# Two more gate blocks of the first merge moved into the last delta head, with the merge's blocks in a new order

## The chip, the cores and the metric
The kernel runs on one core of a Trainium2 chip. The metric is the device time of one launch in microseconds; the median of several executions is given. Engines are named as in the profile: PE (TensorE matmuls), PEld (its weight loads), DVE (VectorE), ACT (ScalarE), POOL (GpSimd) and SP (SyncE, here only a DMA queue).

## What is computed
Two layers over 640 tokens (512 latent, 128 context; the kernel takes both groups together), model width 1024. In each layer four mixers A to D of width 512 read one projection of the normed input, and a merge joins them:

```python
proj = h @ w_in                                  # columns of mixers A, B, C, D and their gate paths
ya, s_fin = gdn_branch(...)                      # A: gated delta rule, 4 heads, both directions, chunks of 64
yb, yc, yd = hyena_branch(...), nat(...), diff_attn(...)
br = einsum('blkw,kwd->blkd', stack([ya, yb, yc, yd]), w_branch)
gates = sigmoid(h @ w_merge + b_merge).reshape(b, l, 4, D_MODEL)
y = sum(gates * br, axis=2) @ w_out
x = x + gate * rmsnorm(y, g_post)
```

Inside one head of A, each chunk of 64 tokens needs the inverse of a unit lower triangular matrix (`triangular_solve`); then a scan goes over the chunks with a state of 128 x 128.

## The kernel before
Activations lie with channels on partitions, 640 tokens along the free axis, in two halves of 320. Every wide product is computed from rounded high and low parts: w_hi times h_hi, w_hi times h_lo, w_lo times h_hi (`product`, L734 onwards). A **block** is 128 output channels: 8 k-tiles x 3 products x 2 halves = 48 matmuls. `eighths` issues a block one k-tile at a time (6 matmuls), so that it can be strewn between other work. Weights arrive one 512 KB block at a time by SP (`stream`) in two `raw` slots; ACT casts the high part (`split_hi`), DVE takes the rounding difference (`split_lo`), each into two slots. Block n may be cast when block n - 2 is through PE. Each of the three is done in the order written for its engine; semaphores (`hi_ready`, `lo_ready`, `block_done`, `proj_taken`) hold the engines together. A finished block lies in one of two PSUM buffers (`psum_a`) until it is taken.

Mixer A has 16 blocks in four heads (four each), then a merge of 12: for each of four pairs two gate blocks and one branch block, which is A's output of four heads times w_branch for 256 channels. The merge multiplies the sigmoid of a gate (ACT) with a branch product (DVE) into `merged`. The other three mixers are followed by merges of the same kind that add.

A head of A runs in two parts. `A_levels` inverts the triangular matrices by doubling in seven levels: for levels 1 to 6 PE makes products q, ACT copies them negated, PE makes products d, DVE updates X and Y by masks, and the next q reads these. `fill(first, end)` puts eighths of the next head's blocks between those steps, 24 in heads 0 to 2. `A_scan` goes over five steps, with eighths between them in heads 0 and 1 (and the next head's preparation in heads 0 to 2). The last head has no next head: gate blocks 0 and 1 of the merge (blocks 16 and 17) are its fill, six eighths in the levels by the table `A_GATES`, ten in the scan by `last_part`. Also in the scan of the last head stand two small products, two sines and DVE's argument steps for mixer B's filters. POOL prepares decay masks and Rv for the head in the buffer that gates use later (`gram` is a view of `gate_sg`); its last step, the clearing of `o_tm`, gives `A_rest`.

In merge(0), PE starts the first branch block with three of the four heads while the last head's output is normed, puts five eighths of the next gate block ahead of the rest, and then goes on pair by pair: branch block, two gate blocks, and behind each of the first three pairs products for modulation vectors that are needed later (`mod_products`, with weights loaded by POOL).

Of the kernel before, what the change touches and what calls it, by code (L numbers as in the profile page):

```python
# [44 lines left out]
def program(nc, I, O):  # L45
# [3 lines left out]
    with ctx:  # L49
# [201 lines left out]
        A_tmv = a.take(3 * TILES, 128)  # L251
        kqn = a.take(2, TILES, 128)
# [20 lines left out]
        A_GATES = {0: (0, 3), 14: (3, 4), 18: (4, 5), 22: (5, 6)}  # L273
# [124 lines left out]
        def _(sp):  # L398
# [11 lines left out]
            for layer in range(DEPTH):  # L410
# [314 lines left out]
        def _(pe):  # L725
# [40 lines left out]
            for layer in range(DEPTH):  # L766
# [348 lines left out]
                for h in range(HEADS):  # L1115
# [14 lines left out]
                    last_part(6, 7)  # L1130
                    for n, (mid, after) in enumerate(((((0, 1), 1, 1), ((2, 3), 1, 2)), (((4,), 2, 2), ((5,), 2, 2)),
                                                      (((6,), 2, 3), ((7,), 3, 4)), (((), 4, 5), ((8, 9, 10), 5, 6)),
                                                      (((11, 12), 6, 7), ((13,), 7, 8)))):
                        def between():
                            if h == HEADS - 1 and n == 0:
                                for i in (2, 3):
                                    pe.wait_ge(layer_in2[i].sem, layer_in2[i].at(layer, 1))
                                held(pe)
                                hidden(0, 0)
                            if h == HEADS - 1 and n == 3:  # L1140
                                pe.wait_ge(hid_sin.sem, hid_sin.at(layer, 1))
# [5 lines left out]
                        if h == HEADS - 1 and n == 0:  # L1147
                            pe.wait_ge(A_ox.sem, A_ox.at(layer, h))
                        A_scan(h, n, between)
                        part(*after)  # L1150
                        if n < 4:
                            last_part(8 + 2 * n, 9 + 2 * n)

                def merge(b, y_sig):
                    pe.wait_ge(y_sig.sem, y_sig.at(layer, HEADS - 1))

                    def pair(i, q, ahead=True):
# [8 lines left out]
                        if first:  # L1166
                            pe.wait_ge(merged_step.sem, merged_step.at(layer, step))
                            if b == 0:
                                pe.wait_ge(A_su.sem, A_su.at(layer, 5 * HEADS))
                            product(q, y_hi, y_lo, HEADS, HEADS, M[:, 1024:2048], range(HEADS - 1))  # L1170
                            if b == 0:
                                next_gate = project(layer, n + 3, p + 2, q + 1, 0, KT)
                                for e in range(2):
                                    next_gate(e)
                                A_out(HEADS - 1, M)
                                for e in range(2, 5):
                                    next_gate(e)
# [9 lines left out]
                        if ahead:  # L1187
                            if first and b == 0:
                                for e in range(5, KT):
                                    next_gate(e)  # L1190
                            else:
                                project(layer, n + 3, p + 2, q + 1, 0)
# [11 lines left out]
                merge(0, A_y)  # L1204
# [327 lines left out]
        def _(act):  # L1532
# [21 lines left out]
            for layer in range(DEPTH):  # L1554
# [154 lines left out]
                ab = lambda i: ab_s[:, 40 * i:40 * i + 40]  # L1709
                A_take(0, 0)  # L1710
# [27 lines left out]
                for h in range(HEADS):  # L1738
# [24 lines left out]
                    for n, units in enumerate(((), (0, 1, 2, 3), (4, 5), (6, 7), (8, 9, 10))):  # L1763
# [12 lines left out]
                def merge(b):  # L1776
                    def pair(i, q, end):
                        n = i * 6 + (base(b) + HEADS * UNIT + 3 * q)
                        step = i * 4 + (8 * b + 2 * q)
                        for s in range(2):  # L1780
                            if b == 0 and s and not (i or q):
                                act.wait_ge(block_done.sem, block_done.at(layer, base(0) + 18))
                                A_hi(19)
# [6 lines left out]
                        if b == 0 and not (i or q):  # L1790
                            sine(layer, 1)
# [9 lines left out]
                merge(0)  # L1801
# [275 lines left out]
        def _(dve):  # L2077
# [68 lines left out]
            for layer in range(DEPTH):  # L2146
# [261 lines left out]
                for h in range(HEADS):  # L2408
# [16 lines left out]
                    if more:  # L2425
                        A_lo(4 * h + 7)
# [7 lines left out]
                    if more:  # L2434
                        A_lo(4 * h + 8)
                        A_lo(4 * h + 9)
                    dve.wait_ge(A_rest.sem, A_rest.at(layer, h + 1))
                    for n in range(5):
                        A_step(h, n)
                        if not more:  # L2440
                            if n in (0, 3):
# [3 lines left out]
                                else:  # L2445
                                    A_lo(18)
# [12 lines left out]
                A_lo(19)  # L2459
# [12 lines left out]
                def merge(b):  # L2472

                    def pair(i, q, ahead=True):
# [7 lines left out]
                        for s in range(2):  # L2482
# [10 lines left out]
                            if b == 0:  # L2493
                                last = mul(halves(out), halves(gate_sg[:, s, :]), br)
                            else:
                                fence()
                                mul(halves(tmp640[:, :]), halves(gate_sg[:, s, :]), br)
                                fence()
                                last = add(out, out, tmp640[:, :])
                            last.then_inc(merged_step.sem, merged_step.step)  # L2500
# [8 lines left out]
                    for j in range(4):  # L2509
                        pair(j // 2, j % 2, b < 3 or j < 3)  # L2510
                        if b == 0 and j == 2:
                            dve.wait_ge(hid_sin.sem, hid_sin.at(layer, 2))
                            dve.wait_ge(layer_in2[4].sem, layer_in2[4].at(layer, 1))
                            dve.wait_ge(B_const.sem, B_const.at(layer, 11))
                            V.scalar_tensor_tensor(dec_abs, dec_abs, -1.0, dec_abs, ALU.mult, ALU.max)
                            for im in range(2):
                                for odd in range(2):
                                    V.tensor_scalar(Fi_t[im][:, :, odd, 0:128], Fi_raw[:, :, im, :].rearrange("p a (c x) -> p a x c", x=2)[:, :, odd, :],
                                                    -1.0, None, ALU.mult)
                            V.memset(Fi_t[0][:, :, 0, 128:129], 2.0 / 768)  # L2520
                            V.memset(Fi_t[0][:, :, 1, 128:129], 0.0)
                            for x in (z1, w_b):
                                V.memset(x[:, SAMPLE:SAMPLE + 1], 0.0)
                            above, below = hid_t[:, 257:512], hid_t[:, 1:256]
                            for i, op in enumerate((ALU.add, ALU.subtract)):
                                tt(hid_eo[0:65, 2 * i, :], above[:, 0:255:2], below[:, ::-1][:, 0:255:2], op)
                                tt(hid_eo[0:65, 2 * i + 1, 0:127], above[:, 1:255:2], below[:, ::-1][:, 1:255:2], op)
                                last = V.tensor_scalar(hid_eo[0:65, 2 * i + 1, 127:128], hid_t[:, 0:1], 1.0 - 2 * i, None, ALU.mult)
                            last.then_inc(dec_ready_l.sem, dec_ready_l.step)

                merge(0)


# [470 lines left out]
```

## Time and profile before
| | us |
|---|---|
| median of 3 executions | 2548.55 |
| lowest, highest | 2547.03, 2548.59 |
| profiled execution | 2547.58 |
| its span on the core | 2546.0 |

The profile is of one execution. Its page gives the busy time of each engine, the chain that ended last, the costliest groups of instructions and the DMA issues. Other views of the trace list instructions in order of time (a bracket is the idle time of that engine before the row, and what ended it), or the busy time of each engine in a stretch with the granted clock of PE (1.00 is full speed). L1542 (ACT copies and casts), L2096 (DVE two-operand steps) and L731 (PE matmuls) are lines of helpers, so tiles tell more than lines. Tile `proj` is psum_a, `mix` is the other PSUM tensor M, `area` the shared working memory.

The last head of A runs from about 302 to 361 us in layer 0 and from 1566 to 1627 us in layer 1. Its levels begin with the products at 305.41 and 1569.32 us.

### The profile page before, as it was taken

To read this page: it belongs to the slowest core of one execution; us is meant where nothing else is said; L and a number is where in the kernel's file an instruction comes from. 1 tells how busy PE (TensorE), PEld (TensorE's weight loads), DVE (VectorE), ACT (ScalarE), POOL (GpSimd) and SP (SyncE) were. 2 spreads that over 40 slices of the span, in tenths; PEclk is the share of its full clock that TensorE was granted. 3 is DMA by queue.
4 is the path that set the end of the run, shared out by engine and by line. 5 is a ranking of instruction groups with operands and counts; after the bars stand their busy time and mean duration, and the time that the engine had idled before them with its cause. 6 is when DMAs were issued, how large, how long until landed. Compare 5 with 4: busy or idle time off the path is not lost. (4 is left out here: it accounts for less than half of the span.)

```text
span 2546.0 us, 56136 instructions
## 1 busy us (share of the span) xinstructions
PE 2450.6 (96%) x23072; PEld 2336.7 (92%) x23072; DVE 1340.0 (53%) x2343; ACT 990.6 (39%) x1909; POOL 321.6 (13%) x398
## 2 busy tenths in 40 slices
PE   6999899999999999999989998999999999999998
PEld 5889889999999999989978887899999999999898
DVE  5566652677433434663555666427773343356644
ACT  4555532333234424542355455323332443254422
POOL 1322210000011101110003222100000010012000
PEclk9999999999999999999989999999999999999999
DMA  7111013111234323214221110231113333222122
GB/s 268 45 31 39 31 50 134 42 43 51 101 110 101 87 100 98 65 55 146 92 75 37 39 36 26 75 117 34 51 51 93 86 83 86 79 69 77 54 105 84
DMA packets 55734, 193.86 MB, mean 76 GB/s; under 512 B 9080, under 2 KB 9246, under 8 KB 55376
## 3 DMA queue, kind: packets, MB, share of 16 engines
q1 hardware_dynamic: 40352, 147.34, 17.3%
q0 software_dynamic: 15152, 43.24, 6.3%
q8 instruction: 170, 2.79, 0.5%
q14 instruction: 60, 0.49, 0.1%
HBM read 177.97 MB, written 8.39 MB: 73 GB/s over the span
## 5 line engine op out<-in xcount | busy, mean ns | idle before, releaser
L731 PE MATMUL proj<-h_hi,w_hi 128*128 128x320 f32 x3072 | 740.6, 321 | 7.4 <-DVE h_lo L2096 3.9
L731 PE MATMUL proj<-h_lo,w_hi 128*128 128x320 f32 x3072 | 705.2, 310 | 0.0
L731 PE MATMUL proj<-h_hi,w_lo 128*128 128x320 f32 x3072 | 699.4, 310 | 1.1 <-issue 1.1
L2096 DVE TENSOR_TENSOR w_lo<-raw,w_hi 128x1024 fp32r<-128x1024 f32 x232 | 288.9, 1246 | 521.0 <-ACT w_hi L1542 520.8
L731 PEld LDWEIGHTS proj<-h_hi,w_hi 128*128 128x128 f32 x3072 | 507.0, 189 | 22.4 <-issue 8.0
L731 PEld LDWEIGHTS proj<-h_lo,w_hi 128*128 128x128 f32 x3072 | 517.3, 189 | 0.0
L731 PEld LDWEIGHTS proj<-h_hi,w_lo 128*128 128x128 f32 x3072 | 514.2, 188 | 1.3 <-issue 1.3
L731 PE MATMUL mix<-area 64*64 64x64 f32 (+6 forms) x8176 | 472.2, 237 | 25.7 <-DVE area L2313 12.1
L731 PEld LDWEIGHTS mix<-area 64*64 64x64 f32 (+4 forms) x8176 | 406.5, 140 | 75.0 <-issue 33.9
L1542 ACT ACTIVATE w_hi<-raw 128x1024 fp32r<-128x1024 f32 x232 | 245.8, 1060 | 584.7 <-PE proj L731 382.1
L1542 ACT ACTIVATE area<-mix 128x256 f32<-128x256 f32 (+8 forms) x462 | 189.3, 433 | 626.9 <-PE mix L731 505.1
L2096 DVE TENSOR_TENSOR area<-area 128x512 f32<-128x512 f32 (+6 forms) x236 | 161.7, 717 | 37.3 <-ACT merged L2018 16.8
L494 POOL TENSOR_TENSOR stat<-stat,neg_half 128x5 f32<-128x5 f32 (+2 forms) x40 | 50.6, 1265 | 772.2 <-DVE stat L2274 330.3
L734 PE MATMUL mix<-ident,area 128*128 128x128 f32 x748 | 118.4, 277 | 10.9 <-DVE area L2096 3.6
L1542 ACT ACTIVATE area<-proj 128x128 f32<-128x128 f32 (+8 forms) x248 | 80.7, 391 | 123.5 <-PE proj L731 114.2
L731 PE MATMUL mix<-y_hi,w_hi 128*128 128x320 f32 x512 | 120.7, 317 | 3.0 <-DVE merged L2096 1.7
L731 PE MATMUL mix<-y_hi,w_lo 128*128 128x320 f32 x512 | 116.6, 309 | 0.0
L731 PE MATMUL mix<-y_lo,w_hi 128*128 128x320 f32 x512 | 116.6, 309 | 0.0
L734 PEld LDWEIGHTS mix<-ident,area 128*128 128x128 f32 x748 | 87.0, 141 | 23.0 <-ACT area L1542 8.7
L731 PEld LDWEIGHTS mix<-y_hi,w_hi 128*128 128x128 f32 x512 | 84.1, 188 | 8.1 <-issue 5.2
L2096 DVE TENSOR_TENSOR area<-area,mix 128x384 f32<-128x384 f32 (+3 forms) x112 | 46.7, 456 | 77.2 <-ACT area L1542 77.2
L731 PEld LDWEIGHTS mix<-y_hi,w_lo 128*128 128x128 f32 x512 | 85.6, 188 | 0.0
(299 smaller groups left out, 2659.0 us busy)
## 6 DMA issues: line engine op xcount, KB each, us to landing
raw<-in_w_in SPq DMA_DIRECT2D x128, 512.0 KB, 3.5
raw<-in_w_mb SPq DMA_DIRECT2D x96, 512.0 KB, 3.5
raw<-in_w_mod POOLq DMA_DIRECT2D x32, 512.0 KB, 4.7
area<-in_bias POOLq DMA_DIRECT2D x64, 128.0 KB, 4.6
raw<-in_w_out SPq DMA_DIRECT2D x16, 512.0 KB, 3.5
out_x<-area SPq DMA_DIRECT2D x10, 512.0 KB, 2.6
merged<-in_w_mod SPq DMA_DIRECT2D x8, 512.0 KB, 11.5
area<-area POOLq DMA_DIRECT2D x64, 64.0 KB, 2.0
```

The source lines that it names most:

```text
L494: P.tensor_tensor(stat[:, at:at + cols], stat[:, at:at + cols], neg_half[:, 0:cols], ALU.pow).then_inc(done_sig.sem, done_sig.step)
L731: return T.matmul(out, l, r, start=start, stop=stop)
L734: return T.transpose(out, src, ident[:, :])
L1542: return A.activation(out, x, ACT.Copy, scale=scale)
L2096: return V.tensor_tensor(out, a_, b_, op)
```

## The change
Four gate blocks (16 to 19) instead of two are issued in the last head, 22 eighths in the levels and 10 in the scan. The merge's blocks are streamed in the order gates 0, 1, 2, 3, branch 0, gates 4, 5, branch 1, gate 6, branch 2, gate 7, branch 3; PE's merge(0), now `join`, follows that order. ACT takes the sigmoids of gates 0 to 3 within the last head, and casts the blocks there; gates 2 and 3 lie in `gate_alt`, memory of the head's transposed inputs (`A_tmv`) that is no longer read. DVE takes the rounding differences of those blocks. `merge` keeps its form for the other three mixers, and DVE's preparation of mixer B's constants goes into a function of its own (`B_prepared`), called after the third pair as before.

```diff
+        gate_alt = view(area, 2, NT, at=a.at - 2 * NT)
...
-        A_GATES = {0: (0, 3), 14: (3, 4), 18: (4, 5), 22: (5, 6)}
+        JOIN_ORDER = (0, 1, 3, 4, 2, 6, 7, 5, 9, 8, 10, 11)
+        JOIN_BRANCH = (20, 23, 25, 27)
+        JOIN_AHEAD = ((21, 22), (24,), (26,), (28, 29))
```

SP:

```diff
-                        stream(base(b) + HEADS * UNIT + j, j, I["w_mb"][layer, b, j, :, :])
+                        stream(base(b) + HEADS * UNIT + j, j, I["w_mb"][layer, b, j if b else JOIN_ORDER[j], :, :])
```

PE:

```diff
                     def fill(first, end):
-                        if h == HEADS - 1 and first in A_GATES:
-                            eighths(0, 16, *A_GATES[first])
-                        if h < HEADS - 1 and first < end:
-                            if first <= 8 < end and h:
-                                eighths(0, 4 * h + 5, first, 8)
-                                pe.wait_ge(A_ox.sem, A_ox.at(layer, h))
-                                first = 8
-                            eighths(0, 4 * h + 5, first, end)
+                        u0 = 4 * h + 5 if h < HEADS - 1 else 4 * HEADS
+                        if h == HEADS - 1:
+                            end = min(end, 22)
+                        if first <= 8 < end and h:
+                            eighths(0, u0, first, 8)
+                            pe.wait_ge(A_ox.sem, A_ox.at(layer, h))
+                            first = 8
+                        eighths(0, u0, first, end)
...
-                    last_part(6, 7)
+                    last_part(22, 23)
...
-                            last_part(7 + 2 * n, 8 + 2 * n)
+                            last_part(23 + 2 * n, 24 + 2 * n)
...
-                            last_part(8 + 2 * n, 9 + 2 * n)
+                            last_part(24 + 2 * n, 25 + 2 * n)
...
+                def join():
+                    for j, n in enumerate(JOIN_BRANCH):
+                        p = HEADS * UNIT + (4, 6, 7, 8)[j]
...
+                        for i, u in enumerate(JOIN_AHEAD[j]):
+                            if j or i:
+                                project(layer, u, p + i, u, p + i)
+                            else:
+                                for e in range(5, KT):
+                                    next_gate(e)
```

ACT:

```diff
+                def join_gate(g):
+                    act.wait_ge(block_done.sem, block_done.at(layer, (17, 18, 19, 20, 22, 23, 25, 27)[g]))
+                    if g >= 4:
+                        act.wait_ge(merged_step.sem, merged_step.at(layer, g - 3))
+                    elif g == 0:
+                        act.wait_ge(A_rest.sem, A_rest.at(layer, HEADS))
+                    slot = (gate_alt if g & 2 else gate_sg)[:, g % 2, :]
+                    taken(A.activation(halves(slot), banks(psum_a[g % 2]), ACT.Sigmoid,
+                                       bias=vecs[:, layer, V_BMERGE + g:V_BMERGE + g + 1]))
...
                         if more and lv == 3:
                             A_take(h + 1, 1)
                             A_hi(4 * h + 7)
+                        if not more and lv == 2:
+                            join_gate(0)
+                            A_hi(18)
                     A_level(h, 5)
+                    if not more:
+                        join_gate(1)
+                        A_hi(19)
                     A_level(h, 6)
...
+                        if not more and n == 1:
+                            join_gate(2)
+                            A_hi(20)
                         if not more and n == 2:
                             sine(layer, 0)
-                            act.wait_ge(block_done.sem, block_done.at(layer, base(0) + 17))
-                            A_hi(18)
+                        if not more and n == 4:
+                            join_gate(3)
+                            A_hi(21)
```

DVE:

```diff
                     update(h, 3)
-                    if more:
-                        A_lo(4 * h + 7)
+                    A_lo(4 * h + 7 if more else 18)
...
                     if more:
                         A_lo(4 * h + 8)
                         A_lo(4 * h + 9)
+                    else:
+                        A_lo(19)
...
-                                    A_lo(18)
+                                    A_lo(20)
...
-                A_lo(19)
+                A_lo(21)
```

## Rows read from the trace of the kernel before
**Rows 1.** The page, part 1: busy us, share of the span, instructions.

```profile
PE 2450.6 (96%) x23072; PEld 2336.7 (92%) x23072; DVE 1340.0 (53%) x2343; ACT 990.6 (39%) x1909; POOL 321.6 (13%) x398
```

**Rows 2.** Busy us of PE, PEld, DVE, ACT, POOL; clock, DMA, GB/s: the first merges.

```profile
374.73:438.14 63.41, 63.41 (x506) 62.02 (x505) 19.15 (x35) 17.95 (x21) 6.49 (x12) 1.00 0.45 150
1640.17:1703.00 62.83, 62.83 (x503) 61.44 (x502) 19.14 (x35) 17.95 (x21) 6.49 (x12) 1.00 0.45 151
```

**Rows 3.** PE, layer 0, last head's levels: start, us, instructions, [idle before <- releaser].

```profile
303.10 0.46 PE L731 MATMUL proj<-h_hi,w_hi 128*128 128x320 f32 x2
...
303.98 0.46 PE L731 MATMUL proj<-h_hi,w_hi 128*128 128x320 f32 x2
...
305.41 1.38 PE L731 MATMUL mix<-ident,area 64*64 64x64 f32 x40 [0.38 <-ACT area L1542]
...
308.10 3.93 PE L731 MATMUL mix<-area 64*64 64x64 f32 x120 [1.31 <-DVE area L2313]
...
319.14 4.70 PE L731 MATMUL mix<-area 64*64 64x64 f32 x140 [2.59 <-DVE area L2313]
...
324.20 3.13 PE L731 MATMUL mix<-area 64*64 64x64 f32 x100 [0.36 <-DVE area L2313]
...
329.42 0.84 PE L731 MATMUL mix<-area 32*32 32x32 f32 x60 [0.40 <-ACT area L1542]
...
331.67 0.80 PE L731 MATMUL mix<-area 64*64 64x64 f32 x20 [0.34 <-DVE area L2305]
...
333.64 0.80 PE L731 MATMUL mix<-area 64*64 64x64 f32 x20 [1.17 <-ACT area L1542]
...
335.53 2.05 PE L731 MATMUL mix<-area,merged 128*128 128x128 f32 x16
```

**Rows 4.** The same in layer 1.

```profile
1583.03 6.06 PE L731 MATMUL mix<-area 64*64 64x64 f32 x140 [2.58 <-DVE area L2313]
```

**Rows 5.** PE in order of time, levels of the third head, layers 0 and 1.

```profile
237.55 1.38 PE L731 MATMUL mix<-ident,area 64*64 64x64 f32 x40 [0.38 <-ACT area L1542]
...
248.14 0.91 PE L731 MATMUL mix<-area 32*32 32x32 f32 x80
...
250.05 1.58 PE L731 MATMUL mix<-area 32*32 32x32 f32 x160
...
254.38 1.20 PE L731 MATMUL mix<-area 64*64 64x64 f32 x34 [0.41 <-issue]
...
278.27 1.94 PE L731 MATMUL mix<-area,merged 128*128 128x128 f32 x16
...
1515.69 0.53 PE L731 MATMUL mix<-area 32*32 32x32 f32 x38 [0.82 <-issue]
```

**Rows 6.** Busy time and granted clock in a stretch of layer 1's last head.

```profile
1582.00:1586.00 4.00, 2.97 (x65) 2.83 (x67) 1.77 (x5) 1.47 (x5) 0.04 (x1) 0.77 0.01 4
```

**Rows 7.** ACT and POOL in order of time, last head and first merge, layer 0.

```profile
314.42 1.56 ACT L1681 ACTIVATE merged<-area,ab_s 128x128 f32<-128x128 f32 x5
...
317.53 0.62 POOL L600 MEMSET merged<- 128x640 f32 x1
...
349.45 0.39 ACT L1542 ACTIVATE area<-mix 128x256 f32<-128x256 f32 x1 [3.60 <-PE mix L731]
...
359.07 1.28 ACT L1786 ACT_TABLE_LOAD   x1
...
360.37 0.79 ACT L1786 ACTIVATE gate_sg<-proj,vecs 128x640 f32<-128x640 f32 x1
...
384.90 1.06 ACT L1542 ACTIVATE w_hi<-raw 128x1024 fp32r<-128x1024 f32 x1 [6.21 <-DMA raw<-in_w_mb]
```

**Rows 8.** The page, parts 5 and 6: casts, differences, loads.

```profile
L2096 DVE TENSOR_TENSOR w_lo<-raw,w_hi 128x1024 fp32r<-128x1024 f32 x232 | 288.9, 1246 | 521.0 <-ACT w_hi L1542 520.8
...
L1542 ACT ACTIVATE w_hi<-raw 128x1024 fp32r<-128x1024 f32 x232 | 245.8, 1060 | 584.7 <-PE proj L731 382.1
...
raw<-in_w_mod POOLq DMA_DIRECT2D x32, 512.0 KB, 4.7
```

More of the change, by code:

```diff
@@ L1144, in between @@
                             part(*mid)
-                            last_part(7 + 2 * n, 8 + 2 * n)
-                        if h == HEADS - 1 and n == 0:
-                            pe.wait_ge(A_ox.sem, A_ox.at(layer, h))
+                            last_part(23 + 2 * n, 24 + 2 * n)
                         A_scan(h, n, between)
@@ L1167, in pair @@
                             pe.wait_ge(merged_step.sem, merged_step.at(layer, step))
-                            if b == 0:
-                                pe.wait_ge(A_su.sem, A_su.at(layer, 5 * HEADS))
                             product(q, y_hi, y_lo, HEADS, HEADS, M[:, 1024:2048], range(HEADS - 1))
[L1171 to L1177, printed above, removed]
                             pe.wait_ge(y_sig.sem, y_sig.at(layer, HEADS))
@@ L1187, in pair @@
                         if ahead:
[L1188 to L1192, printed above, removed]
+                            project(layer, n + 3, p + 2, q + 1, 0)
                             project(layer, n + 4, p + 3, q + 2, 1)
@@ L1207, in B_filters @@
+                join()
                 def B_filters(h):
@@ L1780, in pair @@
                         for s in range(2):
-                            if b == 0 and s and not (i or q):
-                                act.wait_ge(block_done.sem, block_done.at(layer, base(0) + 18))
-                                A_hi(19)
                             act.wait_ge(block_done.sem, block_done.at(layer, n + s + 1))
@@ L1789, in pair @@
                             split_hi(layer, n + j, q + j)
-                        if b == 0 and not (i or q):
-                            sine(layer, 1)
                         later = later_pair(layer, b, 2 * i + q)
@@ L1799, in merge, with join_rows @@
                         pair(j // 2, j % 2, (7 if j < 3 else 6) if b < 3 else (7 if j < 3 else 5))
-                merge(0)
+                def join_rows(j):
+                    later = later_pair(layer, 0, j)
+                    if later is not None:
+                        rows_out(KT + later, mod_rows_later)
+                A_hi(22)
+                sine(layer, 1)
+                join_gate(4)
+                A_hi(23)
+                join_gate(5)
+                A_hi(24)
+                join_rows(0)
+                A_hi(25)
+                join_gate(6)
+                A_hi(26)
+                join_rows(1)
+                A_hi(27)
+                join_gate(7)
+                A_hi(28)
+                join_rows(2)
+                A_hi(29)
+                A_hi(30)
                 def B_hi(u):
@@ L2492, in pair @@
                             br, out = banks(M, 1024 * s), merged[:, i * 4 + (2 * q + s), :]
[L2493 to L2500, printed above, removed]
+                            fence()
+                            mul(halves(tmp640[:, :]), halves(gate_sg[:, s, :]), br)
+                            fence()
+                            add(out, out, tmp640[:, :]).then_inc(merged_step.sem, merged_step.step)
                             if not ahead:
@@ L2510, in merge @@
                         pair(j // 2, j % 2, b < 3 or j < 3)
[L2511 to L2529, printed above, removed]
@@ L2531, in _, with B_prepared @@
-                merge(0)
+                def B_prepared():
+                    dve.wait_ge(hid_sin.sem, hid_sin.at(layer, 2))
+                    dve.wait_ge(layer_in2[4].sem, layer_in2[4].at(layer, 1))
+                    dve.wait_ge(B_const.sem, B_const.at(layer, 11))
+                    V.scalar_tensor_tensor(dec_abs, dec_abs, -1.0, dec_abs, ALU.mult, ALU.max)
+                    for im in range(2):
+                        for odd in range(2):
+                            V.tensor_scalar(Fi_t[im][:, :, odd, 0:128], Fi_raw[:, :, im, :].rearrange("p a (c x) -> p a x c", x=2)[:, :, odd, :],
+                                            -1.0, None, ALU.mult)
+                    V.memset(Fi_t[0][:, :, 0, 128:129], 2.0 / 768)
+                    V.memset(Fi_t[0][:, :, 1, 128:129], 0.0)
+                    for x in (z1, w_b):
+                        V.memset(x[:, SAMPLE:SAMPLE + 1], 0.0)
+                    above, below = hid_t[:, 257:512], hid_t[:, 1:256]
+                    for i, op in enumerate((ALU.add, ALU.subtract)):
+                        tt(hid_eo[0:65, 2 * i, :], above[:, 0:255:2], below[:, ::-1][:, 0:255:2], op)
+                        tt(hid_eo[0:65, 2 * i + 1, 0:127], above[:, 1:255:2], below[:, ::-1][:, 1:255:2], op)
+                        last = V.tensor_scalar(hid_eo[0:65, 2 * i + 1, 127:128], hid_t[:, 0:1], 1.0 - 2 * i, None, ALU.mult)
+                    last.then_inc(dec_ready_l.sem, dec_ready_l.step)
@@ new lines, in joined @@
+                def joined(j):
+                    later = later_pair(layer, 0, j - 1) if j else None
+                    for s in range(2):
+                        if s == 0:
+                            dve.wait_ge(br_mm.sem, br_mm.at(layer, j + 1))
+                        else:
+                            dve.wait_ge(block_done.sem, block_done.at(layer, JOIN_BRANCH[j] + 1))
+                        dve.wait_ge(proj_taken.sem, proj_taken.at(layer, HEADS * UNIT + 2 * j + s + 1))
+                        if s and later is not None:
+                            of, m = later_blocks(later)
+                            dve.wait_ge(mod_sel.sem, mod_sel.at(0, KT + later + 1))
+                            mod_sums(mods[:, of, m:m + 2, :], mod_rows_later, vecs[:, of, V_BMOD + m:V_BMOD + m + 2])
+                        gates = (gate_alt if j % 2 else gate_sg)[:, s, :]
+                        mul(halves(merged[:, 2 * j + s, :]), halves(gates), banks(M, 1024 * s)).then_inc(merged_step.sem, merged_step.step)
@@ L2534, in _ @@
+                joined(0)
+                A_lo(22)
+                A_lo(23)
+                A_lo(24)
+                joined(1)
+                A_lo(25)
+                A_lo(26)
+                joined(2)
+                A_lo(27)
+                B_prepared()
+                A_lo(28)
+                joined(3)
+                A_lo(29)
+                A_lo(30)
+                A_lo(31)
                 parts = ((slice(0, SAMPLE), slice(0, SAMPLE)), (slice(SAMPLE, NT), slice(SAMPLE + 1, SP1)))
```

30 lines of the change are left out of this document (29 added, 1 removed).

## The prediction

> **What bounds the kernel now.** I read the shares of busy time first [rows 1]: TensorE (PE) is busy for 2450.6 of 2546.0 us. So time can go only where PE works less or waits less. The change gives PE no matmul less; it moves some. The second view is therefore the busy time of the two first merges, from which work is taken [rows 2]: between the end of the first branch product and the end of the last, PE is busy for 63.41 of 63.41 us in layer 0 and 62.83 of 62.83 us in layer 1. What is taken out there shortens the span one for one. The third view is PE in order of time through the levels of the last delta head, where the work goes [rows 3, 4]. The reader should look at the brackets, each a wait before the row. In layer 0 the waits are 0.38, 1.31, 2.59, 0.36, 0.40, 0.34 and 1.17 us, together 6.55 us in the 30 us that the levels take. Layer 1 has the same seven, together 6.72 us, of which one is shown. They end with DVE's masked updates or ACT's copies, that is with the chain product, copy, product, update of each level, and no eighth of a gate block stands beside most of them. The same levels of the head before, which has 24 eighths in them, show hardly a wait [rows 5].
>
> **What is taken from the merge.** One eighth is six matmuls, 0.88 us from start to start (303.10 to 303.98, [rows 3]). Of eight gate blocks, two were issued in the last head (16 eighths) and now four are. Per layer 16 x 0.88 = 14.1 us leave the merge, where PE has no wait [rows 2], so 28.2 us leave in all. Branch products, their number and the two blocks of the next branch at the end stay.
>
> **What is added to the last head.** The scan takes 10 eighths before and after; only their numbers change (6 to 15 become 22 to 31). So the 16 go into the levels: 6 there become 22. If none found a wait to fill, they would cost the 14.1 us that the merge gives back, and the sum would be zero. What is won is the idle time that they fill, less what the hand-overs cost.
>
> Idle time left. Before the first products of the levels PE had three eighths and then waited 0.38 us for ACT; it now has two, so the wait is 0.38 + 0.88 = 1.26 us. After the last products the sixth eighth stood beside DVE's two copies; now the last fill is empty (its end is cut to 22), so that wait is open: the last products start at 333.64 and take 0.80 us, the next work starts at 335.53 [rows 3], 1.09 us. All other waits have one to three eighths ahead of them. The longest, 2.59 us before the products of level 3, gets (5,7), (7,8) and (8,10), five eighths or 4.4 us. Left are 1.26 + 1.09 = 2.35 us a layer.
>
> Hand-overs. In the third head the levels run from 237.55 to 278.27, 40.72 us [rows 5]. Less a wait of 0.41 us and 22 eighths (19.36 us), 20.95 us are the levels' own. In the last head they run from 305.41 to 335.53, 30.12 us [rows 3]; less three eighths (2.64 us) and the six waits inside (6.17 us) 21.31 us. One level of the last head works in halves where the other heads use quarters: 120 products in 3.93 us [rows 3] against 0.91 + 1.58 us [rows 5], 1.44 us more, which this change leaves alone. So 21.31 - 1.44 = 19.87 us stand against 20.95, and ten more groups of eighths cost 1.08 us. The changed head has nine more than before: I take 1.0 us a layer, from 0 (the difference is something else) to 1.5.
>
> Clock. In layer 1 the granted clock falls to 0.77 in a 4 us stretch [rows 6], which is time spent at the lower level of 1.2 GHz in place of 2.4, just after the wait of 2.58 us [rows 4]. There 140 products take 6.06 us, against 4.70 us in layer 0 at the full clock [rows 3], 1.36 us more. With the wait filled I expect the full clock; if it falls nevertheless, the 1.36 us stay.
>
> Sum. Layer 0: 6.55 - 2.35 - 1.0 = 3.2 us. Layer 1: 6.72 - 2.35 - 1.0 + 1.36 = 4.7 us. Together 7.9 us. The levels of the third head show one short wait for nothing visible in each layer, 0.41 and 0.82 us [rows 5]. Last heads may get the same, 0 to 1.2 us, and I take 0.6. So 7.3 us.
>
> **Moved steps and their queues.** ACT. The sigmoid of the first gate block now stands after level 2's five key copies and ahead of level 3's copy, with a table load and a weight cast. The keys end at 314.42 + 1.56 = 315.98 us now [rows 7]. With five eighths ahead (4.4 us, of which 1.31 us fills a wait) and 0.3 us of hand-overs, 3.4 us in all, they end near 319.4. The sigmoid also waits for POOL's last clearing, which ends at 317.53 + 0.62 = 318.2 us [rows 7] and hangs on an early DVE step that does not move. Load 1.28, sigmoid 0.79 [rows 7] and cast 1.06 us [rows 8] end near 322.5. The first half of level 3's products comes near 323.5: PE is through with level 2 at 319.14 - 2.59 = 316.55 us now [rows 3], to which come 3.4 us, three eighths (2.6 us), 0.2 us of hand-overs and 0.7 us, half of the 1.38 us of such products [rows 5]. The slack is 1.0 us; behind the sigmoid stands level 3's copy, and behind that PE. The cost is zero, and 1 us for each us of delay beyond the slack. The table load is one more per layer, since sigmoids now stand on both sides of the first sine of the filters; the sine itself stays where it is.
>
> What a table switch costs decides part of that slack. After its load at 359.07 us the sigmoid starts at 360.37, 1.30 us later [rows 7]. The Trainium skill, ScalarE: Activation LUTs, section "What ACT_TABLE_LOAD costs", counts 1.28 us for the load and 1.38 us for a drain with every switch. By that, ACT would be 0.4 us late in each layer and the gain 0.8 us smaller; the row shows no drain, and I go by the row.
>
> The second sigmoid and cast (1.85 us) stand ahead of ACT's copies for the last level. PE has (17,18), the middle products and (18,20) after it: covered. The third follows the second scan step and the fourth the last; steps come 4 us apart (3.60 us of waiting and 0.39 us of copy [rows 7]) and the pair takes 1.85 us: covered. DVE's three extra rounding differences take 1.25 us each [rows 8], beside level 3's products, the products ahead of the scan, and the scan. All other heads have the same two in their levels and three convolutions more. SP's loads follow the casts, so four blocks come in the last head, where the DMA engines are hardly busy (0.01 in [rows 6]). In the first merge order and distance of loads stay. There ACT once waited for a load, until 384.90 us [rows 7]. The block that takes that place (unit 24) is needed after three eighths, a gate block and a branch block (48 matmuls each, as eight eighths), at 374.73 + 2.6 + 7.0 + 7.0 = 391.4 us at the earliest; cast and difference take 2.3 us, so 4.2 us are left. POOL's loads of modulation weights follow their products, now 14 us apart in place of 21; one lands in 4.7 us [rows 8]. DVE's preparation for the next mixer stands ahead of the block that is needed 7 us later: covered.
>
> **Rivals.**
> A, the gain is too small to be seen. The clock falls again in layer 1 (1.36 us), hand-overs cost 1.5 us a layer (1.0 more), all the visible "issue" waits come (0.6 more), and ACT overdraws its slack by 0.4 us in each layer. That takes 3.8 us from 7.3 and leaves 3.5: 2545.0 us. For it speaks that PE, being in order, delays the chain by each eighth that stands between product and copy where there was no wait. Against it, the third head, which shows all that at once, is what the sum rests on. One of these alone changes little.
> B, slower. ACT is in order and the first sigmoid waits for POOL. If POOL's clearing came late, level 3's copy, PE and all levels would stand, one us for one. It decides from 320.7 us, where the load ends, plus 1.0 us of slack. To be slower by 0.2% it must cost 7.3 + 5.1 = 12.4 us, 6.2 us a layer, a clearing near 328 us, and 2554 us in all. The trace has 318.2 us, ten earlier, and POOL's inputs do not move: unlikely.
> C, more is won. If the two waits left open are filled by what follows and hand-overs cost nothing, the gain nears 7.9 + 4.7 + 2.0 = 14.6 us; half of it between is 11 us, 2537.5 us. Nothing in the trace points to it, since the order on PE is fixed.
> D, the change does not do what it says: the eighths are there but the merge waits for weights in their place. ACT stood 6.21 us for the one late load [rows 7]; if PE stood half of that to all of it in each merge, 6.2 to 12.4 us would go, which gives 2547.5 to 2553.7 us. Against it, PE has no wait there now [rows 2], and each block still has the 7 us of the one before it.
>
> **How the numbers follow.** The profiled execution took 2547.58 us with its span of 2546.0; the median is 2548.55. From the profiled span I expect about 2538.7; from the median 2548.55 - 7.3 = 2541.25 us. Bounds: no hand-over cost and no issue wait give 7.3 + 2.0 + 0.6 = 9.9 us (2538.65); A gives 2545.0. Chances: the forecast 0.70, A 0.14, B 0.05, C 0.05, D 0.06. About 0.2%, 5.1 us, is what a measurement of this kernel can tell from no change. The forecast is beyond it nearly always, and C always; A is within, D by two thirds. So faster 0.75, same 0.18, slower 0.07. The range goes from 2537.5, half way to the best case, to 2545.5, just past A.
>
> **What would show it.** The two first merges should be 14.1 us shorter with PE still without waits. The levels of the last head should last about 41 us between first products and the products after the last level, with two waits over 1 us (before the first products and after the last) and no clock under 1.00 in layer 1. ACT's first sigmoid should end ahead of the copy of level 3, with none of PE's waits there ended by ACT. Wrong would be a wait at level 3 ended by ACT, a wait for w_hi or w_lo in the merge, or levels of 44 us or more.

## The result, and the profile after

| | us |
|---|---|
| before, median of 8 executions | 2544.82 (2540.57 to 2548.59) |
| changed, median of 8 executions | 2535.53 (2533.15 to 2538.34) |
| ratio | 0.9964, 95% interval 0.9955 to 0.9972 |
| changed, profiled execution | 2533.15, span 2531.6 |

The change makes the kernel 9.3 us faster (the interval of the ratio means 7.1 to 11.5 us). The forecast was a gain of 7.3 us, which lies inside that interval, and a time of 2541.25 us; the measured time lies under the low end of the range, 2537.5. Of the 5.72 us between 2541.25 and 2535.53, 3.73 are the starting level (2548.55 was the median of three executions, 2544.82 is that of eight) and 2.0 are a gain larger than forecast.

The page of the changed kernel, part 1, beside [rows 1]. PE has the same 23072 matmuls and is busy for 2.7 us less, in a span 14.4 us shorter; ACT has two table loads more.

```profile
PE 2447.9 (97%) x23072; PEld 2332.2 (92%) x23072; DVE 1339.8 (53%) x2343; ACT 991.8 (39%) x1911; POOL 320.9 (13%) x398
```

The changed kernel in stretches: busy us of PE, PEld, DVE, ACT and POOL, clock, DMA share, GB/s. The first two rows are the first merges and answer to [rows 2]. The next two go in each layer from the first eighth of the last head to the first products of the next mixer, and the fifth covers what lies between those two.

```profile
383.42:432.75 49.33, 49.33 (x411) 47.95 (x410) 17.05 (x33) 14.28 (x17) 6.45 (x12) 1.00 0.52 171
1640.02:1689.35 49.33, 49.33 (x411) 47.95 (x410) 17.05 (x33) 14.28 (x17) 6.48 (x12) 1.00 0.52 171
300.20:446.83 146.63, 142.47 (x1563) 134.55 (x1561) 66.72 (x127) 47.34 (x80) 23.37 (x27) 1.00 0.26 86
1556.80:1703.43 146.63, 142.45 (x1563) 134.52 (x1562) 66.72 (x127) 47.34 (x80) 23.35 (x27) 1.00 0.26 86
446.83:1556.80 1109.97, 1080.36 (x10042) 1033.40 (x10041) 598.75 (x1036) 450.39 (x887) 140.01 (x175) 1.00 0.24 74
```

The kernel before, in the same stretches between the same products.

```profile
302.04:452.23 150.19, 141.58 (x1563) 134.51 (x1562) 66.83 (x127) 46.28 (x79) 23.63 (x27) 1.00 0.26 84
1565.94:1717.66 151.72, 142.94 (x1562) 135.98 (x1561) 66.84 (x127) 46.27 (x79) 23.61 (x27) 0.99 0.25 83
452.23:1565.94 1113.71, 1083.49 (x10042) 1036.41 (x10041) 598.75 (x1036) 450.97 (x887) 140.03 (x175) 0.99 0.24 74
```

The reader should see three things. The merge of layer 0 is 14.08 us shorter (63.41 in [rows 2], 49.33 now) and PE still has no wait in it. The same holds for layer 1: its row in [rows 2] ends three matmuls early (503 for 506), and up to 1703.58 it takes 63.41 us too. The two stretches that the change touches are 3.56 and 5.09 us shorter, 8.65 us in all. The other 5.8 us of the 14.4 lie elsewhere: 3.74 between the layers, 1.84 ahead of the first stretch (302.04 against 300.20), and 0.17 at the end. The experiments test whether those belong to the change.

The levels of the changed kernel's last head, PE in order of time, beside [rows 3, 4]; the last two rows are layer 1.

```profile
300.20 0.64 PE L734 MATMUL proj<-h_hi,w_hi 128*128 128x320 f32 x2
...
303.57 1.38 PE L734 MATMUL mix<-ident,area 64*64 64x64 f32 x40 [1.26 <-ACT area L1570]
...
320.98 1.38 PE L734 MATMUL mix<-area 64*64 64x64 f32 x40
322.29 0.56 PE L734 MATMUL proj<-h_hi,w_hi 128*128 128x320 f32 x2
...
323.37 2.55 PE L734 MATMUL mix<-area 64*64 64x64 f32 x80
...
344.35 2.05 PE L734 MATMUL mix<-area,merged 128*128 128x128 f32 x16 [1.09 <-DVE area L2365]
...
1560.17 1.38 PE L734 MATMUL mix<-ident,area 64*64 64x64 f32 x40 [1.26 <-ACT area L1570]
...
1600.96 1.27 PE L734 MATMUL mix<-area,merged 128*128 128x128 f32 x9 [1.09 <-DVE area L2365]
```

Of seven waits a layer the two that were forecast are left, 1.26 and 1.09 us, and the levels last 344.35 - 303.57 = 40.78 us where about 41 were forecast. ACT beside level 3, which answers to [rows 7]:

```profile
315.92 1.56 ACT L1709 ACTIVATE merged<-area,ab_s 128x128 f32<-128x128 f32 x5
317.49 1.28 ACT L1746 ACT_TABLE_LOAD   x1
318.78 0.79 ACT L1746 ACTIVATE gate_sg<-proj,vecs 128x640 f32<-128x640 f32 x1
319.47 1.05 ACT L1570 ACTIVATE w_hi<-raw 128x1024 fp32r<-128x1024 f32 x1
321.83 1.02 ACT L1570 ACTIVATE area<-mix 128x320 f32<-128x320 f32 x2 [1.30 <-PE mix L734]
```

Load, sigmoid and cast are through 1.30 us before PE has the products that ACT's next copy reads. POOL's last clearing ends at 315.44 + 0.63 = 316.07 us, ahead of the load. The sigmoid follows the start of its table load by 1.29 us (1.30 in the kernel before). The Trainium skill, ScalarE: Activation LUTs, section "What ACT_TABLE_LOAD costs", adds a drain of 1.38 us; this row shows none.

### The profile page after: what moved, and what is told of

Read it like the earlier page. It is cut to its first block and busy times, and to the rows that moved or that the text cites. A ratio compares the mean times of both kernels' runs of the same rounds, so it can differ in the third digit from the quotient of the medians.

```text
span 2531.6 us, 56132 instructions
## 1 busy us (share of the span) xinstructions
PE 2447.9 (97%) x23072; PEld 2332.2 (92%) x23072; DVE 1339.8 (53%) x2343; ACT 991.8 (39%) x1911; POOL 320.9 (13%) x398
## 5 line engine op out<-in xcount | busy, mean ns | idle before, releaser
L734 PEld LDWEIGHTS mix<-y_lo,w_hi 128*128 128x128 f32 x512 | 85.6, 188 | 0.0
```

The costliest lines, as they stand in the source:

```text
L734: return T.matmul(out, l, r, start=start, stop=stop)
```

## The experiments

**The same kernel again.** What part of the 14.4 us is chance, and how often does the clock fall in the last heads of the kernel before? e1 and e7 are the kernel before, e2 and e8 the changed one, each without an edit.

> The kernel before, unchanged, once more, to see what differs between executions of one program. Theory (chance): the change itself is worth 8.6 us between the two profiles (10.7 us more in the levels of layer 0, 9.1 in layer 1, 14.1 less in each merge, 0.3 less in the scans); the other 5.8 us of the 14.4 us between the spans, of which 1.8 lie in the opening up to the last head of layer 0 and 3.7 between the first merge of layer 0 and the last head of layer 1, are places where the clock was at its lower level in one execution and not in the other. Then this profile has a span between 2537 and 2546 us, the levels of both last heads with the same seven waits (6.5 to 6.8 us), and other places and another number of stretches at the lower clock; the ratio is 1.000 within 0.001. Rival (the change acts elsewhere too): the opening and the stretch between the layers take as long as in the first profile of before, within 0.5 us.

> The changed kernel, unchanged, once more, on the same chip as the kernel before. Theory: 8.6 us faster, so a ratio of 0.9966, with 0.2 to 1.5 us either way from the clock in layer 1's last head (the kernel before loses 1.4 us there only where its clock falls); both levels take 40.8 us with waits of 1.26 and 1.09 us again. Rival (what the spans say): 14.4 us faster, ratio 0.9943. By the forecast of 7.3 us the ratio is 0.9971.

> The kernel before a third time, for two more last heads. Theory: the seven waits again, and in at least one of the two last heads a stretch at the lower clock that costs 0.9 to 2.2 us; levels of 31 us or more there. Rival (chance): none, levels of 30.1 us in both.

> The changed kernel a third time. Theory: no stretch at the lower clock in either last head, levels of 40.8 us, 146.6 us from the first eighth of the last head to the next mixer's first products in both layers. Rival (chance): a stretch at the lower clock in one of them, 0.9 us or more longer.

Measured: e1 2546.41 us beside 2546.01 for the kernel before in the same runs, ratio 1.0001 (0.9992 to 1.001). e2 2536.22, ratio 0.996 (0.9947 to 0.9974). e7 and e8 are single executions of 2545.66 and 2533.28 us. The span of e1, 2546.9 us, lies just past the expected 2537 to 2546, and its start up to the last head agrees within the 0.5 us that the rival named; the stretch between the layers, 2.35 us shorter, does not. The interval of e2 holds the expected 8.6 us and not the 14.4 of the spans. The windows of the kernel before, second profile (e1), columns as above:

```profile
302.42:454.83 152.41, 144.26 (x1562) 137.58 (x1561) 66.39 (x127) 46.25 (x79) 23.38 (x27) 0.98 0.25 82
1566.19:1717.67 151.48, 142.90 (x1562) 136.10 (x1561) 66.83 (x127) 46.25 (x79) 23.61 (x27) 0.99 0.25 83
454.83:1566.19 1111.36, 1081.90 (x10042) 1034.84 (x10041) 598.90 (x1036) 450.51 (x887) 140.01 (x175) 0.99 0.23 74
```

Third profile of the kernel before (e7):

```profile
302.20:453.93 151.73, 142.95 (x1562) 135.98 (x1561) 66.81 (x127) 46.25 (x79) 23.62 (x27) 0.99 0.25 83
1565.66:1717.37 151.71, 142.94 (x1563) 135.98 (x1562) 66.80 (x127) 46.24 (x79) 23.61 (x27) 0.99 0.25 83
```

The changed kernel, e2 and then e8:

```profile
300.56:447.19 146.63, 142.47 (x1563) 134.54 (x1562) 66.75 (x127) 47.34 (x80) 23.37 (x27) 1.00 0.26 86
1559.91:1706.53 146.62, 142.43 (x1562) 134.52 (x1561) 66.74 (x127) 47.34 (x80) 23.36 (x27) 1.00 0.26 86
```

```profile
300.93:447.53 146.60, 142.44 (x1562) 134.51 (x1561) 66.72 (x127) 47.38 (x80) 23.39 (x27) 1.00 0.27 86
1557.08:1703.68 146.60, 142.43 (x1563) 134.52 (x1561) 66.70 (x127) 47.37 (x80) 23.38 (x27) 1.00 0.26 86
```

Six stretches of the changed kernel take 146.60 to 146.63 us. Six of the kernel before take 150.19, once, and 151.48 to 152.41 else. What the longer ones have in common is a granted clock under 1.00 and products that take longer than in [rows 3]. Two groups of e1's layer 0 that show it, behind waits of 1.31 and 1.17 us (an eighth stands between the second wait and the group), and one of its layer 1, behind the wait of 1.17 there:

```profile
308.48 5.26 PE L731 MATMUL mix<-area 64*64 64x64 f32 x120 [1.31 <-DVE area L2313]
...
337.23 2.93 PE L731 MATMUL mix<-area,merged 128*128 128x128 f32 x16
...
1600.06 2.98 PE L731 MATMUL mix<-area,merged 128*128 128x128 f32 x16
```

and in e7's two layers, with the clock beside the first of them below:

```profile
319.29 6.07 PE L731 MATMUL mix<-area 64*64 64x64 f32 x140 [2.59 <-DVE area L2313]
...
1582.75 6.06 PE L731 MATMUL mix<-area 64*64 64x64 f32 x140 [2.58 <-DVE area L2313]
```

```profile
319.00:325.00 6.00, 5.71 (x134) 5.57 (x136) 2.02 (x6) 2.33 (x7) 0.00 (x0) 0.72 0.01 3
```

In [rows 3] the 120 products took 3.93 us, the 140 took 4.70 and the 16 took 2.05. So TensorE was at its lower level, 1.2 GHz, for a part of five of six last heads of the kernel before: in three of them behind the wait of 2.58 or 2.59 us, in two behind that of 1.17, in one of these behind that of 1.31 as well. In none of six of the changed kernel was it there. The Trainium skill, TensorE: Matmul & The Clock Gate, section "What's actually happening", says of the start of a kernel that the number of slow matmuls differs from run to run. In these profiles the like is seen in the last heads: the same 16 products of layer 0 took 2.05, 2.93 and 2.05 us.

The gain in the two stretches is thus 8.65 us in the first pair of profiles, 5.78 + 4.86 = 10.64 us for e1 and e2, and 5.13 + 5.11 = 10.24 us for e7 and e8, on average 9.8; the medians say 9.3 and 9.8 us, and the single executions e7 and e8 lie 12.4 apart. The stretch between the layers took 1107.7 to 1113.7 us over all profiles of this study, long and short without a pattern by kernel (1112.7 in e2, 1111.4 in e1), so the 3.74 us there are put down to chance. Ahead of the first stretch the three profiles of the kernel before have 302.0 to 302.4 us and those of the changed one 300.2 to 300.9, which looks like an effect; but e6 below, which is the kernel before up to that point, has 300.23. In the first and third of the kernel before most of it is there within the first 38 us, where PE waits for weights by DMA: 2.94 and 2.84 us ahead of one group of products, for which the changed kernel waited 1.85 to 2.33. In e1 PE is busy for 271.6 us of the start, for 269.2 with the same 3859 matmuls in the changed kernel. The edit touches neither, so these microseconds are not counted as its gain; why the weights land later stays open.

**The two open waits filled.** The same 22 eighths, with two that stood between a level's two products (levels 1 and 3) put ahead of the first products and behind the last.

```diff
+                    LAST_AT = [0]
+                    LAST_FILL = list((3, 2, 0, 2, 1, 2, 0, 2, 1, 3, 1, 2, 2, 1))
                     def fill(first, end):
...
                         if h == HEADS - 1:
-                            end = min(end, 22)
+                            first = LAST_AT[0]
+                            end = LAST_AT[0] = first + LAST_FILL.pop(0)
```

> The changed kernel with the same 22 eighths placed anew in the levels of the last head: three ahead of the first products (was two), one after the last products (was none), none between product q and product d of levels 1 and 3 (was one each). Theory (what is won is the idle time that is filled): the wait before the first products falls from 1.26 to 0.38 us, the one after the last from 1.09 to 0.2 or less, no new wait over 0.3 us opens, since q and d had no wait between them, and the levels and what stands ahead of them lose 1.8 to 2.1 us a layer: 3.6 to 4.2 us less than the changed kernel, 12.5 us less than the kernel before (ratio 0.9951). Rival (eighths between q and d hide ACT's copies): waits of 0.4 to 0.9 us open at levels 1 and 3 and the time is that of the changed kernel within 1 us.

Measured: 2531.56 us, ratio 0.9948 (0.9934 to 0.9961). Its two stretches, and the one wait left in layer 0's levels:

```profile
300.36:444.88 144.52, 142.29 (x1562) 134.48 (x1561) 66.89 (x127) 47.34 (x80) 23.62 (x27) 1.00 0.26 87
1552.59:1697.11 144.52, 142.27 (x1563) 134.48 (x1561) 66.90 (x127) 47.34 (x80) 23.60 (x27) 1.00 0.27 87
```

```profile
303.73 1.38 PE L734 MATMUL mix<-ident,area 64*64 64x64 f32 x40 [0.38 <-ACT area L1574]
```

Each stretch is 2.11 us shorter than in the changed kernel, where the two eighths could fill 0.88 + 1.09 = 1.97 us; the places that they left show no wait. This version beats both kernels: the one before by 14.5 us (2546.01 - 2531.56) and the changed one by 4.2 by its stretches and 4.7 by the medians (2536.22 - 2531.56); 3.6 to 4.2 were expected.

**The eighths in the wrong places.** The same number of eighths again, with the gaps between the updates of levels 0 to 3 and the products of the next level left empty and the eighths heaped where there had been no wait.

```diff
+                    LAST_FILL = list((2, 0, 3, 0, 3, 0, 3, 0, 3, 3, 1, 2, 2, 0))
```

> The changed kernel with the 14 eighths of levels 0 to 4 placed where the kernel before had no wait: three each between q and d of levels 1 to 4, none after the first products and after d of levels 1 to 3 (the merge and the number of eighths as in the changed kernel). Theory (place decides, not number): the waits before the products of level 1 (1.3 us), level 4 (0.4) and in part level 3 (0.4 to 0.8) open again, while four fewer hand-overs give back 0.4 us: 1.4 to 2.1 us a layer more, 2.8 to 4.2 us in all against the changed kernel, ratio to before 0.9978 to 0.9984. Rival (only the number of eighths counts): the time of the changed kernel within 1 us.

Measured: 2540.71 us, ratio 0.9983 (0.9974 to 0.9992). Layer 0:

```profile
303.44 1.38 PE L734 MATMUL mix<-ident,area 64*64 64x64 f32 x40 [1.26 <-ACT area L1574]
306.13 1.60 PE L734 MATMUL mix<-area 64*64 64x64 f32 x40 [1.31 <-DVE area L2382]
...
321.50 0.80 PE L734 MATMUL mix<-area 64*64 64x64 f32 x20 [0.37 <-DVE area L2382]
...
328.73 0.80 PE L734 MATMUL mix<-area 64*64 64x64 f32 x20 [0.36 <-DVE area L2382]
...
346.45 2.05 PE L734 MATMUL mix<-area,merged 128*128 128x128 f32 x16 [1.09 <-DVE area L2369]
```

```profile
300.07:448.92 148.85, 142.63 (x1562) 134.72 (x1561) 65.28 (x127) 47.36 (x80) 23.38 (x27) 1.00 0.25 84
```

The 1.31, 0.37 and 0.36 us are back (2.04 us) and the stretch is 148.85 - 146.63 = 2.22 us longer; layer 1 has 2.24. Together that is 4.5 us, as by the medians (2540.71 - 2536.22), a little more than the 2.8 to 4.2 expected. The work taken from the merge is the same, so the gain follows the waits that the eighths fill. The clock held at 1.00 with these five waits.

**ACT made late.** The first sigmoid of each last head is computed six more times, each with a drain, ahead of the one that is kept.

```diff
+                    for _ in range(6 if g == 0 else 0):
+                        A.activation(halves(slot), banks(psum_a[g % 2]), ACT.Sigmoid,
+                                     bias=vecs[:, layer, V_BMERGE + g:V_BMERGE + g + 1])
+                        A.drain()
                     taken(A.activation(halves(slot), banks(psum_a[g % 2]), ACT.Sigmoid,
```

> The changed kernel with the first gate's sigmoid computed seven times in place of once, so that ACT is some 5 us later ahead of level 3's copy. From the changed kernel's trace ACT's cast ended 1.3 us ahead of that copy, and the copy stands 1.1 us ahead of the products that wait for it, since an eighth is between: a slack of 2.3 us. Theory: PE waits for ACT before the products d of level 3 for 2.4 to 3.2 us in each layer, and for nothing else that is new; 5 to 6 us more in all. By the prediction's slack of 1.0 us it would be 4 us a layer, 8 us in all. Rival (ACT does not stand in PE's way at all): no wait ended by ACT at level 3 and no more time.

A single execution took 2544.43 us beside 2540.15 for one of the kernel before; with single executions as far apart as 2540.57 and 2548.59 that settles nothing, and the rows are read instead. ACT:

```profile
319.07 5.11 ACT L1747 ACTIVATE gate_sg<-proj,vecs 128x640 f32<-128x640 f32 x6
324.24 0.79 ACT L1750 ACTIVATE gate_sg<-proj,vecs 128x640 f32<-128x640 f32 x1
```

PE at level 3, layers 0 and 1:

```profile
326.36 4.10 PE L734 MATMUL mix<-area 64*64 64x64 f32 x80 [2.64 <-ACT area L1570]
...
1590.13 3.87 PE L734 MATMUL mix<-area 64*64 64x64 f32 x80 [2.65 <-ACT area L1570]
```

```profile
300.48:451.37 150.89, 144.08 (x1563) 136.07 (x1562) 66.75 (x127) 51.87 (x86) 23.38 (x27) 0.99 0.25 83
1564.24:1714.93 150.69, 143.86 (x1562) 135.87 (x1561) 66.71 (x127) 51.89 (x86) 23.37 (x27) 0.99 0.25 83
```

ACT is 324.24 - 319.07 = 5.17 us later. The products after level 3's copy start 326.36 - 303.85 = 22.51 us into the levels (which begin at 303.85 here) instead of 323.37 - 303.57 = 19.80, so 2.71 us late; 2.46 us were slack. And behind the wait the 80 products take 4.10 and 3.87 us in place of 2.55: one wait of 2.6 us, put where the changed kernel has none, brings the lower clock back in both layers, at 1.55 and 1.32 us. Delay and clock together are the 4.26 and 4.06 us by which the stretches are longer, 8.3 in all where 5 to 6 were expected: the expectation had the wait right and no clock in it.

**The kernel before with its two longest waits occupied.** Three eighths' worth of products that nobody reads run in the waits ahead of levels 1 and 3.

```diff
                             eighths(0, 16, *A_GATES[first])
+                        if h == HEADS - 1 and first in (2, 8):
+                            pe.wait_ge(*((proj_taken.sem, proj_taken.at(layer, 16)) if first == 2 else (A_ox.sem, A_ox.at(layer, h))))
+                            for k in range(first // 4 + (first == 2)):
+                                for w, t in ((w_hi, h_hi_v), (w_hi, h_lo_v), (w_lo, h_hi_v)):
+                                    mm(psum_a[1][:, 0:HALF], w[:, 0, k, :], t[:, k, 0:HALF])
+                                    mm(psum_a[1][:, 512:512 + HALF], w[:, 0, k, :], t[:, k, HALF:NT])
```

> The kernel before with products that nobody reads in two of the last head's waits: one eighth's worth ahead of the products of level 1 (a wait of 1.31 us) and two ahead of level 3's (2.59 us), written to a PSUM buffer that is free there. No work leaves the merge, and the products are shorter than the waits. Theory (part of the gain is the clock: with the waits filled it does not fall in the last heads): no stretch at the lower clock in either last head, levels of 30.1 to 30.4 us in both layers, against 31.3 to 32.3 us in three of the four last heads of before profiled so far; 1.3 to 3.5 us less in all, ratio 0.9986 to 0.9995. Rival (the clock falls by chance, wherever): one or two such stretches in the last heads as before, ratio 1.000 within 0.0003.

Measured: 2545.03 us, ratio 0.9998 (0.9989 to 1.0007). Layer 1:

```profile
1566.87 3.94 PE L731 MATMUL mix<-area 64*64 64x64 f32 x120 [0.23 <-DVE area L2319]
...
1577.90 4.69 PE L731 MATMUL mix<-area 64*64 64x64 f32 x140 [0.63 <-DVE area L2319]
...
1592.40 0.80 PE L731 MATMUL mix<-area 64*64 64x64 f32 x20 [1.17 <-ACT area L1548]
...
1594.82 2.82 PE L731 MATMUL mix<-area,merged 128*128 128x128 f32 x16
```

The products behind the two occupied waits run at the full rate, but in this layer the clock falls later, at 1594.82 (2.82 us for 2.05), behind the short waits that were left. Layer 0 shows no fall, and its stretch takes 150.19 us, as the one head of the kernel before with the full clock. One of two heads against five of six, and no difference in the time: the theory of this run, no fall in either head and 1.3 to 3.5 us less, missed, and its rival holds. Two of seven waits occupied do not end the falls, and the run doesn't show what the clock is worth.

## Why the prediction was right, and where it was not

**What bounds the kernel** held: each first merge became 14.08 us shorter, forecast 14.1, and no wait came into it. Rival D is out.

**The sum of the waits** held and was a little low. Without the clock it forecast 3.2 us for layer 0 and 6.72 - 2.35 - 1.0 = 3.4 for layer 1. The stretches give 150.19 - 146.63 = 3.56 us where the clock was full. The hand-overs were 0.78 us a layer in place of 1.0: the levels take 40.78 us, less a wait of 1.09 and 20 eighths (17.6 us) 22.09, against 21.31 before. Another 0.13 us went in the scan (39.20 us from 335.53 to 374.73 before, 39.07 from 344.35 to 383.42 now). The allowance of 0.6 us for "issue" waits was not needed; the levels show none. Rival A, whose parts these are, is out. C would have needed the two waits closed that stayed open at 1.26 and 1.09; that the time lies even below C's 2537.5 us comes of the starting level, and not of what C describes.

**The slack of ACT** held in effect. The cost was zero as forecast, and e5 shows the second half of rival B to be real, that a late ACT makes PE late; its first half, a late POOL, did not come. But the slack is 2.46 us and not 1.0. ACT's own part is 1.30 us. The rest the forecast overlooked: between PE's products and the next ones that read ACT's copy stands eighth (10,11), at 322.29, which covers another part of a delay. And the price of a delay is more than one for one, since the clock comes on top.

**The clock term failed in size.** The step was the 1.36 us for layer 1 in the sum, and nothing for layer 0. That is what one profile showed. Over the stretches the kernel before loses to the clock 0 and 1.53 us in the first profile, 2.22 and 1.29 in e1, 1.54 and 1.52 in e7 (each stretch less 150.19, the one with the full clock). The mean is 2.7 us for both layers, twice the term. So the sum should have been 2 x 3.56 + 2.7 = 9.8 us, and 9.3 and 9.8 were measured. The executions whose granted clock is on record point the same way. At a clock of 0.995 over the whole execution six of the kernel before have a mean of 2543.2 us and eight of the changed one 2535.4, 7.8 us apart (8.9 at 0.994, of 20 and three); the mean clock is 0.9939 over 49 executions of the kernel before and 0.9951 over 14 of the changed one. That the filled waits end the falls in the last heads is borne out by six heads without one against five of six with one, and by e5, where one wait put back brought them back. It is not every wait: e6 had one head with a fall after two were occupied, and e4 none with five open.

**The starting level failed.** "From the median 2548.55 - 7.3 = 2541.25": the three executions behind it lay 1.6 us apart, eight lie 8 us apart with a median 3.73 us lower. Much of that spread goes with the clock: executions of the kernel before with a granted clock of 0.993 or less have a mean of 2546.7 us (18), those with 0.995 or more one of 2542.4 (11). The 2538.7 beside the forecast starts from a span, which is 1.6 us less than the time of its own execution (2546.0 and 2547.58). Nor did the range hold such a spread: it was made of bounds of the gain alone. With the same gain and the later median the forecast would have been 2537.5. This is the larger part of the miss: a gain of 9.8 us is still inside the 9.9 that the forecast's own bounds allowed, and it is the level that carries the time past the low end.

## What to carry to other kernels

Work moved from a stretch where the bounding engine has no wait into one where it has some gains what it fills and not what it moves: here 14.1 us moved gave 3.6 a layer, and placing the same pieces by the brackets in the trace (e3) gave 2.1 more, against them (e4) 2.2 less. Where waits go with a lower clock, count its cost over several profiles of the same kernel, since one profile shows it in one place only. And a forecast of a time, other than of a gain, is no narrower than the spread of the executions it starts from.

## What was not expected of the hardware

The lower clock appeared in the same kernel after waits of 1.31, 2.59 and 1.17 us in different executions, and did not after the same waits in others (e4 kept the full clock through 1.26, 1.31 and 1.09). Of the seven waits of 2.6 us in the profiles of the kernel before and of e5, five were followed by it. What decides which wait brings it stays open. Six sigmoids with a drain behind each took 5.17 us from the first start to the seventh, 0.86 each; the seventh, without one, is followed by the next step of ACT 0.69 us after its start (324.24 to 324.93). A drain on ACT costs about 0.17 us here.
